# adaLN with w_ada as moving 8 KB rows, norm a block ahead, and first inputs of a stage loaded in the stage before it

## The edit

The first loads: w_ada for shift and scale comes in eight pieces of 128 rows with 2048 columns each, and is the moving operand against a broadcast silu(c); the columns are then picked out of the products by a multiplication with the identity and a sum. WA's pieces wait for pieces of w_ada. The gate part is loaded in block 0 and used at the end of block 1. The statistics run two blocks ahead, the norm stands at item 1, and the transposes at items 3 to 9. The w_out fold, the w_if and the q, k weight products move one block back. Several buffers are laid out anew so that first inputs of stages two and three lie over buffers that are free by then; za moves from W1 to W2, and om stands ahead of ga in the steps. The common waits for stage one and two are replaced by waits for single signals. In stage two the gates are copied and turned a step earlier (9 and 10 in place of 10 and 11), and the chain's log runs behind the last step's gates; its matmuls stand beside the first q tiles of stage three.

```diff
-        def load_ada(piece):
-            if piece >= 2:
-                sp.wait_ge(*p_ada.of(piece - 2))
-            sp.dma_start(out=stg[piece % 2][:], in_=w_ada_d[:, piece * 512:(piece + 1) * 512].rearrange("(k p) n -> p k n", p=P)).then_inc(*d_ada[piece % 2].inc(piece))
+        def load_ada(j):
+            if j >= 4:
+                sp.wait_ge(*p_ada.of(j - 4))
+            sp.dma_start(out=wada[j % 4][:], in_=w_ada_d[j * P:(j + 1) * P, 0:2 * D]).then_inc(*d_ada[j % 4].inc(j))
...
+        load_x(0)
+        load_pos(0)
+        for j in range(8):
+            load_ada(j)
...
+                if i == 6 and a == 0:
+                    for g in range(2):
+                        sp.wait_ge(*p_ada.of(7))
+                        sp.dma_start(out=stg[g][:], in_=w_ada_d[:, (4 + g) * 512:(5 + g) * 512]...).then_inc(*d_wg[g].inc())
+                if i == 4 and a == NBLK - 1:
...
+                    load_h(0)
+                    load_unit(0)
+                    load_unit(1)
...
+            if a == 1:
+
+                for c in range(2):
+                    sp.wait_ge(*p_gate.of(c))
+                    sp.dma_start(out=stg[c][:], in_=w_out_d[:, c * 512:(c + 1) * 512]...).then_inc(*d_fold[c].inc())
...
+            if u == NQ - 3:
...
+                sp.dma_start(out=xcc[0][:], ...); sp.dma_start(out=xmc[c][:], ...); sp.dma_start(out=omc[c][:], ...)
# GpSimd
-        load_wa(3)
-        load_wa(4)
...
+        rows_in(0)
+        pl.wait_ge(*d_ada[2].of(2))
+        load_wa(3)
+        pl.wait_ge(*d_ada[0].of(4))
+        load_wa(4)
+        pl.wait_ge(*d_ada[3].of(7))
+        for c in range(3):
+            load_wa(c)
...
-        phase1_done(pl)
-        for c, (dst, src) in enumerate(((0, 6144), (512, 6656), (1024, 4096), (1536, 4608))):
+        pl.wait_ge(*p_pa.of(NBLK - 1, *A_TILES[-1]))
+        for s in d_qst + d_vst:
+            pl.wait_ge(*s.total())
+        for c, (dst, src) in enumerate(((0, 6144), (512, 6656), (1024, 4096), (1536, 4608), (2048, 2560))):
             pl.dma_start(out=W2[:, :, dst:dst + 512], ...)
# TensorE
-        for piece in range(4):
-            pe.wait_ge(*d_ada[piece % 2].of(piece))
-            for jj in range(4):
-                j = piece * 4 + jj
-                for k in range(8):
-                    ins = pe.matmul(bank(0)[:, j:j + 1], stg[piece % 2][:, k, jj * 128:(jj + 1) * 128], siluc[:, k:k + 1], ...)
+        for j in range(8):
+            if j == 4:
+                for k2 in range(4):
+                    turn_x(0, k2)
+            pe.wait_ge(*d_ada[j % 4].of(j))
+            for n in range(4):
+                ins = pe.matmul(bank(n), sbc[:, j, :], wada[j % 4][:, n * 512:(n + 1) * 512], ...)
...
-            turns = {5: 0, 7: 1, 9: 2, 11: 3}
+            turns = {3: 0, 5: 1, 7: 2, 9: 3} if a else {7: 0, 9: 1, 10: 2, 11: 3}
...
-        phase1_done(pe)
         pe.wait_ge(*d_w1.total())
...
+            if u == 0:
+
+                tile(b, s, 0)
+                tile(b, s, 1)
+                qk(0)
+                tile(b, s, 2)
...
-            if s == 11:
+            if s == 10:
                 pe.wait_ge(*a_if.of(b))
# ScalarE
-                    if i == 3:
+                    if i == (1 if a else 5):
                         norm(a + 1)
# VectorE
+        for n in range(4):
+            ve.tensor_tensor(dg[:, 4 * n:4 * n + 4, :], bank(n)..., ident_f..., ALU.mult)
+        for n in range(4):
+            ve.reduce_sum(shsc[:, 4 * n:4 * n + 4], dg[:, 4 * n:4 * n + 4, :], axis=AX.X)
...
-                    if pi < 2:
-                        stats(a + 1, 2 * pi)
-                        stats(a + 1, 2 * pi + 1)
+                if a + 2 < NBLK and pi >= 6:
+                    stats(a + 2, 2 * pi - 12)
+                    stats(a + 2, 2 * pi - 11)
# order of the items
-    OTHERS = [it for i in range(8) for it in (("om", i), ("ga", i))]
+    OTHERS = [("om", i) for i in range(8)] + [("ga", i) for i in range(8)]
```

More of the change, by code:

```diff
@@ L255, in build_nc @@
     at_w1 = A.off
-    W1 = A.alloc("W1", [P, 8, 2560], BF16)
+    W1 = A.alloc("W1", [P, 8, 2048], BF16)
     after_w1 = A.off
     A.off = at_w1
+    wada = [A.alloc("wada%d" % i, [P, 2048], F32) for i in range(4)]
+    assert A.off <= after_w1
+    A.off = at_w1
     stg = [A.alloc("stg%d" % i, [P, 8, 512], F32) for i in range(2)]
[L261 to L265, removed]
     assert A.off <= after_w1
@@ L275, in build_nc @@
     xn = [A.alloc("xn%d" % i, [P, D], BF16) for i in range(4)]
+    gate_s = A.alloc("gate_s", [P, D], F32)
+    at_sbc = A.off
+    sbc = A.alloc("sbc", [P, 8, 128], F32)
+    A.off = at_sbc
+    fold = [A.alloc("fold%d" % i, [P, 2, 512], BF16) for i in range(2)]
     hT = [A.alloc("hT%d" % i, [P, 8, BLK], BF16) for i in range(2)]
@@ L311, in build_nc @@
     lnb_bc = A.alloc("lnb_bc", [P, D], F32)
+    wr = [A.alloc("wr%d" % i, [P, 8, 512], BF16) for i in range(3)]
+    ogT = A.alloc("ogT", [P, 4, BLK], BF16)
+    tg0 = A.alloc("tg0", [P, BLK], F32)
+    assert A.off <= at_w1
+    A.off = at_w1
+    xcc0 = A.alloc("xcc0", [P, 8, BLK], BF16)
+    xmc = [A.alloc("xmc%d" % i, [P, 8, P], BF16) for i in range(2)]
+    omc = [A.alloc("omc%d" % i, [P, D], BF16) for i in range(2)]
     Cst = A.alloc("Cst", [P, 8, 257], F32)
     Cb = A.alloc("Cb", [P, 8, 257], BF16)
[L314 to L336, removed]
     m2 = A.alloc("m2", [P, 512], F32)
@@ L350, in build_nc @@
     nm3 = A.alloc("nm3", [P, 4], F32)
-    A.off = A.at["yminT"]
+    assert A.off <= after_w1
+    A.off = after_w1
+    qT = A.alloc("qT", [P, 8, BLK], BF16)
+    vt = [A.alloc("vt%d" % i, [P, 4, 257], BF16) for i in range(2)]
+    kt = [A.alloc("kt%d" % i, [P, D], BF16) for i in range(2)]
+    smT = A.alloc("smT", [P, 4, 128], BF16)
+    hg = [A.alloc("hg%d" % i, [P, D], F32) for i in range(2)]
+    hn = [A.alloc("hn%d" % i, [P, D], BF16) for i in range(4)]
+    og = A.alloc("og", [P, 4, 512], BF16)
+    m1 = A.alloc("m1", [P, 512], F32)
+    assert A.off <= after_w2
+    A.off = A.at["hB%d" % (NBLK % 2)]
     cn = A.alloc("cn", [P, 128], F32)
@@ L360, in build_nc @@
     cU = [A.alloc("cU%d" % i, [P, 128], F32) for i in range(2)]
+    A.off = after_w2
+    yminT = A.alloc("yminT", [P, 8, BLK], BF16)
+    mT = A.alloc("mT", [P, 8, BLK], BF16)
+    xcc = [xcc0, A.alloc("xcc1", [P, 8, BLK], BF16)]
+    zmc = A.alloc("zmc", [P, 8, BLK], BF16)
+    gac = A.alloc("gac", [P, 8, BLK], BF16)
+    hTc = A.alloc("hTc", [P, 8, BLK], BF16)
+    xr = [A.alloc("xr%d" % i, [P, D], F32) for i in range(4)]
+    orr = A.alloc("orr", [P, 4, 3, 264], F32)
+    zac = A.alloc("zac", [P, 4, 512], BF16)
+    e1 = [A.alloc("e1_%d" % i, [P, BLK], F32) for i in range(2)]
+    tg = [tg0] + e1
     A_ITEMS = [("k", 0), ("v", 0), ("k", 1), ("v", 1), ("q", 0), ("v", 2), ("q", 1), ("v", 3), ("q", 2), ("q", 3), ("q", 4), ("q", 5)]
@@ L568, in sync_prog @@
[L568 to L609, removed]
@@ new lines, in sync_prog @@
+        for a in range(NBLK):
+            if a == 0:
+                load_x(1)
+            if a + 1 < NBLK:
+                load_pos(a + 1)
+            sp.wait_ge(*a_ht.of(a, 7 if a else 3))
+            if a == 0:
+                sp.wait_ge(*v_ht.of(7))
+            sp.dma_start(out=hT_d[a], in_=hT[a % 2][:].rearrange("p k n -> p (k n)")).then_inc(*d_hst[a % 2].inc(a))
+            for i, (kind, n) in enumerate(A_ITEMS):
+                if i == 4 and a + 2 < NBLK:
+                    load_x(a + 2)
+                if i == 6 and a == 0:
+                    for g in range(2):
+                        sp.wait_ge(*p_ada.of(7))
+                        sp.dma_start(out=stg[g][:], in_=w_ada_d[:, (4 + g) * 512:(5 + g) * 512].rearrange("(k p) n -> p k n", p=P)).then_inc(*d_wg[g].inc())
+                if i == 4 and a == NBLK - 1:
+                    sp.wait_ge(*a_xn.of(a, 3))
+                    sp.wait_ge(*p_ht.of(a, 3))
+                    sp.wait_ge(*p_pa.of(a - 1, *A_TILES[-1]))
+                    sp.wait_ge(*d_hst[0].of(a - 1))
+                    for s in d_fst:
+                        sp.wait_ge(*s.total())
+                    for s in range(2):
+                        sp.wait_ge(*d_vst[s].of(1, 2 + s))
+                    for at in range(26, 32):
+                        sp.wait_ge(*d_qst[at % 6].of(at))
+                    load_h(0)
+                    load_unit(0)
+                    load_unit(1)
+                if kind == "v":
+                    sp.wait_ge(*a_v.of(a, n))
+                    sp.dma_start(out=v_d[a * BLK + n * P:a * BLK + (n + 1) * P, :], in_=vev[n % 2][:]).then_inc(*d_vst[n % 2].inc(a, n))
+                    continue
+                for half in range(2):
+                    at = (a * 8 + PAIRS.index((kind, n))) * 2 + half
+                    sp.wait_ge(*g_rope.of(a, kind, n, half))
+                    if kind == "k":
+                        for hh in range(2):
```

(153 more changed lines are left out.)

202 lines of the change are left out of this document (108 added, 94 removed).

## What the kernel has to compute

```python
# x (8, 4096, 1024) f32, one layer
ada = silu(c) @ w_ada + b_ada                     # w_ada 1024 x 3072
shift, scale, gate = split(ada, 3)
h = layer_norm(x) * (1 + scale) + shift
q_a, k_a, v_a, z_a, x_m, z_m, o_m, g_a, g_m = split(h @ w_in)   # 8192 columns
q, k = rope(q_a, pos), rope(k_a, pos)             # 12 q heads, 4 kv heads of 128
o_att = softmax-weighted sum of 3 dilated window attentions (dilation 1, 4, 16)
y_att = (o_att * silu(z_a)) @ w_pa
xc = silu(causal_conv(x_m))
qm, km, vm = per-head 256 x 256 products of xc, xc, x_m
gates = concat(qm, km, vm) @ w_if + b_if          # log_i, log_f
hm = mlstm_chunkwise(qm, km, vm, log_i, log_f)    # 4 heads, chunks of 128
y_m = ((layer_norm(sigmoid(o_m) * hm) * mh_norm_w + skip * xc) * silu(z_m)) @ w_pm
merged = sigmoid(g_a) * y_att + sigmoid(g_m) * y_m
y = layer_norm(alpha * x + gate * (merged @ w_out)) * ln_g + ln_b
```

## Where the time went without the edit

| what | before |
|---|---|
| median of 3 runs | 2229.0 us (2224.62 to 2243.03) |
| the profiled execution's own time / its span | 2235.29 us / 2233.5 us |
| granted TensorE clock, core 0 | 0.886 |
| busy: TensorE / VectorE / ScalarE / GpSimd | 1785.6 / 1298.5 / 1017.1 / 946.4 us |
| TensorE in 588 to 1236 us (stage two) | 632.9 of 648 us busy, clock 0.99 |
| TensorE in 562 to 588 us | 0.36 of 26 us busy, clock 0.56 |
| TensorE in 218 to 275 us | 21.1 of 57 us busy, clock 0.73 |
| TensorE in 275 to 332 us | 55.5 of 57 us busy, clock 0.76 |
| VectorE, GpSimd in 332 to 389 us (a block) | 43.7, 37.8 of 57 us busy |
| VectorE, GpSimd in 446 to 503 us (a block) | 36.1, 35.8 of 57 us busy |
| DMA in 0 to 120 us | 23.47 MB, mean 196 GB/s |

### Its profile

One profiled execution on the slowest core, in us unless ns is written; L12 is line 12 of the kernel. 1 busy time (PEld: TensorE's weight loads), 2 busy tenths in 40 slices (PEclk: granted clock), 3 DMA queues, 4 the chain that ended last, 5 costly groups with the idle time before them and its releaser, 6 DMA issues.

```text
span 2233.5 us, 29615 instructions; the slowest of 8 cores (2199.5 to 2233.5 us)
## 1 busy us (share of the span) xinstructions
PE 1785.6 (80%) x9887; PEld 940.3 (42%) x9887; DVE 1298.5 (58%) x3087; ACT 1017.1 (46%) x2156; POOL 946.4 (42%) x991
## 2 busy tenths in 40 slices
PE   3788398679489999999999557977787778787875
PEld 3643173334245555555555233433343334343332
DVE  0166447666267567667667355565757565747554
ACT  0222112231268778887777355543444444444421
POOL 1055336666321121123223044655564647474733
PEclk9999679889799999999999766979787879888888
DMA  9746423663864554655444522728282838382733
GB/s 187 188 150 202 125 87 98 172 163 96 165 161 145 161 150 152 167 150 154 144 130 130 192 81 90 253 82 269 76 279 80 254 105 251 108 260 100 236 104 122
DMA packets 265320, 347.29 MB, mean 155 GB/s; under 512 B 71504, under 2 KB 225232, under 8 KB 254928
## 3 DMA queue, kind: packets, MB, share of 16 engines
q1 hardware_dynamic: 159376, 240.66, 33.7%
q10 hardware_dynamic: 85504, 84.29, 12.2%
q0 software_dynamic: 20288, 20.45, 6.6%
HBM read 258.43 MB, written 108.40 MB: 164 GB/s over the span
## 4 chain that ended last, share of the span: by engine, by line
PE 40%; DVE 8%; ACT 7%; DMA 7%; POOL 4%; issue 4%; ACTq 2%; SPq 2%; POOLq 0%; DVEq 0%
PE ps L65 38%; DMA o_d<-orow 3%; DMA y<-xr 2%; ACTq L110 2%; SPq L110 2%; PE ps L68 2%; DVE Cst L89 1%; POOL yminT L83 1%; DVE xr L83 1%; ACT hn L71 1%; ACT vt L71 1%; ACT e L71 1%; DVE e L89 1%; DVE bn L101 1%; ACT Pb L71 1%
## 5 line engine op out<-in xcount | busy, mean ns | idle before, releaser
L65 PE MATMUL ps<-hB,W 128*128 128x512 bf16 x1536 | 367.8, 383 | 1.5 <-DVE ob L89 1.5
L83 POOL TENSOR_TENSOR qr<-rt,rt 128x512 bf16<-128x512 f32 x128 | 245.2, 1952 | 244.1 <-DVE rt L83 244.1
L65 PE MATMUL ps<-hT,WA 128*128 128x512 bf16 x1024 | 247.7, 401 | 32.3 <-DVE rt L83 23.0
L71 ACT ACTIVATE Pb<-sm,orow 128x256 bf16<-128x256 f32 (+1 forms) x384 | 181.5, 473 | 90.6 <-DVE orow L92 90.3
L65 PEld LDWEIGHTS ps<-hB,W 128*128 128x128 bf16 x1536 | 141.9, 99 | 147.7 <-issue 11.7
L86 POOL TENSOR_SCALAR ob<-tnh 128x512 bf16<-128x512 f32 x128 | 100.2, 783 | 219.5 <-ACT tnh L71 208.0
L65 PE MATMUL ps<-W,hB 128*128 128x512 bf16 x768 | 182.0, 380 | 0.0
L65 PEld LDWEIGHTS ps<-hT,WA 128*128 128x128 bf16 x1024 | 103.9, 103 | 162.9 <-issue 26.0
L83 POOL TENSOR_TENSOR rs<-mv,cols 128x4 f32<-128x4 f32 x48 | 10.8, 224 | 363.5 <-DVE mv L104 351.3
L89 DVE SCALAR_TENSOR_TENSOR cacc<-xm,convw,cacc 128x512 f32<-128x512 bf16 x192 | 159.8, 832 | 6.8
L92 DVE CUSTOM_DVE_ANT_0 sm<-ps,masks 128x256 f32<-128x256 f32 (+1 forms) x384 | 128.2, 390 | 57.1 <-PE ps L65 34.3
(11 more groups left out here) (174 smaller groups left out, 3589.2 us busy)
## 6 DMA issues: line engine op xcount, KB each, us to landing
wr<-wbf_d SPq DMA_DIRECT2D x56, 1024.0 KB, 7.6
xt<-x SPq DMA_DIRECT2D x32, 512.0 KB, 7.0
xr<-x ACTq DMA_DIRECT2D x32, 512.0 KB, 6.6
y<-xr SPq DMA_DIRECT2D x32, 512.0 KB, 8.1
o_d<-orow SPq DMA_DIRECT2D x96, 132.0 KB, 3.2
orr<-o_d ACTq DMA_DIRECT2D x24, 528.0 KB, 11.3
stg<-w_ada SPq DMA_DIRECT2D x6, 2048.0 KB, 26.7
q_d<-qr SPq DMA_DIRECT2D x96, 128.0 KB, 1.7
```

The costliest lines, as they stand in the source:

```text
L65: return self.real.matmul(*a, **k) if self.real is not None else Nothing()
L71: return self.real.activation(*a, **k) if self.real is not None else Nothing()
L83: return self.real.tensor_tensor(*a) if self.real is not None else Nothing()
```

## A guess before measuring

The prediction took one TensorE sequence with four waiting stretches as the path to the end; savings of 42 + 42 + 20 + 20 = 124 us gave 2105 us, 8 in 10 between 2065 and 2145.

## Timing with the edit

The kernel now needs 4.3% less time.

The changed kernel takes 2135.6 us (median of 4, 2130.2 to 2139.0) against 2229.3 us (median of 4 of the kernel before): a ratio of 0.9565 with a 95% interval of 0.9521 to 0.9608, so 93.7 us less. Some executions of each of these kernels show a lower granted clock on one die and take some per cent longer, and the times and ratios here are of the others.

The account below looks back on a forecast made before the run.

Parts of the forecast that it names:

- Start: Before the first projection tile at 108.9 us: only 12 to 14 MB needed first, 62 to 71 us plus some 5; gain 42 us.
- The q pieces of WA then come just in time: In the start: longer w_ada rows may load faster than 196 GB/s, but WA's q pieces then arrive only just in time.
- Projection stage: Stage one: most of TensorE's 58.2 us wait for xn goes with rows normalised a block ahead, about 49 us a block; 42 us.
- The wait for rt, VectorE's rope products, stays: In the block that folds w_out: the 23.0 us wait stays, its load still being issued only at a block's end.
- Stage one to two: TensorE's 26.0 us wait for Qs goes as Qs, Vs, hB load before; W2, wanted 27 us later, may be late; 20 us.
- Stage two to three: 23.6 us wait for cn and some 5 us of gate chain: gates turned a step earlier, chain beside q tiles; 20 us.
- The clock should gain rather than lose: TensorE's granted clock, 0.56 to 0.76 after the four gaps, should gain rather than lose; no size in us given.

## Review

### Why the prediction was nearly right in its sum and not in its parts

The kernel took 2135.6 us where 2105 was forecast, in a range of 2065 to 2145: 93.7 us less in place of 124. The main cause of the gain is the start. The first projection tile begins 45.5 us sooner (108.2 to 62.7 us), though block 0 gives 12 us back. Next come the norm a block ahead, worth 31 to 35 us, and the change from stage two to three with 23.5 us. The forecast lies within its range because the range was wide; of its four terms two came out in size, one at half and one at nothing.

- **Start, forecast 42 us: right in size, by a rate that was wrong.** The forecast counted 12 to 14 MB at the old rate of 196 GB/s plus 5 us, which gives a first tile at 67 to 76 us and a gain of 33 to 42; it came at 62.7. Slightly more bytes had moved by then, 14.9 MB by 62 us on core 0, but at 241 GB/s, and from the last w_ada product to the first tile it took 8 us and not 5. That 42 came so near to 45.5 is in part luck. With all of WA issued first, as before, the tile came at 81.1 us, so the order of the loads is 16 to 18 of the 45.5 us. With w_ada in 2 KB rows it came at 73.7. The rest was not tried alone; the trace suggests the tail behind the last w_ada, where one-column products held TensorE for 27.5 us before and the moving form for 10.6 us over its last three pieces.
- **"The q pieces of WA then come just in time": wrong, some 8 us.** Block 0 lost its 14.0 us of gate products and yet took 60.6 us against 62.5, so 12 us came back. TensorE waited for WA in it, 9.7 us on core 0, and with WA issued first block 0 took 52.6 us, 8.0 less. The other 4 us are a wait that the forecast did not have: in block 0 the norm now stands at item 5 and not 3, and TensorE waited 9.6 us for the normalised rows (xn) where it had waited 5.4 (mean of six cores).
- **Projection stage, forecast 42 us, measured 22: the norm brought most of its term, block 0 took some back.** Putting the old norm schedule back cost 31 to 35 us; the 12 us of block 0 go against it. The forecast's ground was weak: it took 57 us for a block and room for 49, but plain blocks took 51.2 us, so 49 would have meant 2 us each. And the wait for xn went only where extra matmuls had just let the other engines catch up: it is under 0.5 us in blocks 2 and 4, behind the gate products and the w_if products, and 5.8 to 8.3 us in blocks 1, 3, 5 and 6 (mean of six cores). Blocks 2 and 4 gained 9.1 and 9.3 us by it, blocks 5 and 6 only 1.3 and 0.6; half of the 10.6 us of block 3 is a shorter wait for rt (22.7 to 17.4). In a plain block the statistics of the block after next stand behind the last ropes on VectorE, and TensorE is four items ahead when they are made. With the statistics two ropes earlier blocks 5 and 6 fell from 49.9 and 51.0 to 43.5 and 45.2 us, below the 49 that was forecast. The forecast took the room on VectorE as enough and didn't ask where in its order the statistics stand.
- **The wait for rt, VectorE's rope products, stays: right in kind.** On core 0 it was 26.2 us in stage one before and 34.9 after, in 12 waits in place of 2.
- **Stage one to two, forecast 20 us: this step failed.** The gap fell by 20.2 us and the first block of stage two grew by 19.3. The wait for Qs ended at a moment at which the transfers were the limit anyway: W2, which lies over WA and can be loaded only once WA is free, follows there with five pieces. With the old common wait put back, gap and block together took 123.0 us against 118.8; with one W2 piece in place of five, block 0 took 95.0 us and not 113.0. The forecast had asked only whether W2 is late for its own matmuls. It isn't what TensorE waited for: beside it the stores of the attention results (orow) took 10.9 us to land in place of 2.5 with one piece, and through three buffers they stop VectorE (22.3 us), then ScalarE's probabilities (Pb), then TensorE (19.2 us). The early loads also made W2 later: issued in front of stores of q, they cost GpSimd a wait of 6.9 us for a q buffer, and W2 was issued 16.9 us behind the last projection matmul in place of 9.9. What that delay alone costs was not tried.
- **Stage two to three, forecast 20 us, measured 23.5: right.** The gap fell by 29.8 us, stage three gave 6.3 back. Nothing was run on it alone; the wait for cn, the first of the gate factors, went from 23.6 to 2.7 us in the trace.
- **The clock should gain rather than lose: right, and small.** The mean granted clock of core 0 went from 0.886 to 0.895. The 0.56 that the forecast named was read inside the gap, with TensorE standing; behind the gap it was 0.71 in 590 to 600 and 1.00 in 600 to 610 us of the kernel before. What the clock gave in us is not separated.

The forecast's 42 + 42 + 20 + 20 against 45.5 + 22 + 1 + 23.5, with 1 us more in the rest of stage two: the missing 30 us are the whole of the term on the first loads of stage two (19) and half of the projection's (20), of which block 0 took back 12 and the plain blocks never gained the rest, less some 8 us by which the start, the last change and the rest of stage two came out better.

The Trainium skill, page "Perfetto Trace Analysis", section "DMA Optimizations", says that batching transfers, as from 2 KB to 4 or 8 KB, can raise throughput greatly. The row size measured here doesn't bear that out as a price per byte: 2 KB rows moved 11.81 MB in 71.3% of the engines' time in 5 to 60 us, 8 KB rows 12.13 MB in 71.5%. The page "DMA: Bandwidth & Descriptors" of the Trainium skill, section "Queues, rings and completion order", says that a DMA engine takes turns between its queues by the packet. That would let WA get on faster beside shorter w_ada packets. No run here shows it: with 2 KB rows block 0 had no wait for WA, but it also began 11.0 us later, and the queue of WA moved 2.10 MB in 5 to 60 us in place of 1.95.

### What to carry to other kernels

A gap at a change of stage is worth its length only if nothing else ends just behind it: look at the DMA share there, and at what the same transfers will hold up once the engines don't stand. Work issued a block ahead is ahead only if its own inputs are, so follow it back over every engine's order; here moving the statistics two ropes forward took 6 us from each plain block, though the kernel was not shown to be faster. A load issued early also stands in front of what its queue has to issue next: here 13 loads in front of the last stores of q made the next weights 7 us late. Hold back the loads that the first tile doesn't need, but price the stretch in which they are then awaited as well.

### What the runs showed of the hardware

The casting loads of weights (f32 in HBM to bf16) take far more of the DMA engines' time per byte written than plain loads: before, in 5 to 60 us, they wrote 3.73 MB in 59.8% of the engines' time, where plain loads moved 7.24 MB in 44.1%, or 16.0% against 6.1% for each MB. They read twice what they write, so per byte read it is 8.0% against 6.1%; their packets were also smaller, 1.0 KB written on average against 2.2 KB, and no run separates the two.

```profile
DMA packets 6961, 10.98 MB, mean 200 GB/s; under 512 B 300, under 2 KB 3940, under 8 KB 6960
...
q0 software_dynamic: 3688, 3.73, 59.8%
q1 hardware_dynamic: 3272, 7.24, 44.1%
```

These are the queues of the kernel before in 5 to 60 us, core 0. In the changed kernel, which holds WA back, the mean rate of that stretch is 256 GB/s, and 231 with WA issued first again. Much of this rise is in the counting, which takes a casting load by what it writes. By bytes read, an estimate from the same rows, it is 267 GB/s before, 280 with WA first and 291 in the changed kernel.

Small stores beside a bulk load of weights land late: 132 KB took 10.9 us from issue to landing (median) beside five pieces of W2 and 2.5 us beside one.
